# Second layer of a two-layer decoder step: output gate and SiLU gate as float32r products by feature, in a ring of three weight tiles

## The chip, the cores and the metric

The kernel runs on one core of one Trainium2 chip, as one launch. The metric is the device time of that launch in microseconds; the median of the runs is taken.

## The reference

One inference step of two layers on 512 prompt tokens and 8 sample tokens of width 1024. Layer 0 is attention. Layer 1, which the change touches, is an mLSTM layer of width 2048 in 4 heads of 512:

```python
xm, og, z = jnp.split(h @ w_in, 3, axis=-1)
xc = silu(conv_b + sum(xpad[:, j:j + T] * conv_w[j] for j in range(4)))
q = headwise(xc, w_q); k = headwise(xc, w_k); v = headwise(xm, w_v)
...
hc, C, n, m = mlstm_chunkwise(q, k * (M_HEAD_DIM ** -0.5), v, i_pre, f_pre, C0, n0, m0)
hc = hc * sigmoid(og)
hn = ((hc - mu) * rsqrt(var + EPS)) * out_g
out = (hn + skip * xc) * silu(z)
return x + out @ w_out, C, n, m, new_buf
```

`headwise` multiplies blocks of four features. The prompt starts from an empty memory. Each of the 8 sample rows carries a memory C of 512 x 512 for each head, which is read, scaled, given a rank-one update (`k` times `v`), written back, and multiplied by that row's `q`. The result is float32, and C, n, m of prompt and sample are outputs too.

## The kernel before

The launch is a sequence of stages with a barrier between them: layer 0, then `build_conv_and_gates` (columns of `xm`, the convolution, the i and f gates, and the z columns of head 0), then `build_mlstm` (the four heads), then `build_out` (the output product). Tokens are `TOK` = 520 (512 + 8); activations by feature are tiles of 128 features x 520 tokens, taken in two halves of 260 columns.

In the earlier stages a float32 product is written as three float32r products: `columns` (L1393) multiplies a weight tile of 1024 x 128, split into a high part (cast on ScalarE, `cast_w`, L1145) and a low part (subtracted on GpSimd, L1232), by the split activations. It issues 2 halves x 8 blocks x 3 products = 48 matmuls of 260 columns for a tile (L1400).

In `build_mlstm` every engine runs its own program in order; semaphores are the only coupling. A head on TensorE (`head`, L2125) is, in this order:

- `qk` (L2016): q and k by feature, 128 x 260 float32, into four banks `col_ps`, copied out by ScalarE;
- `by_token` (L2023): q and k rows of the 8 sample tokens (L2029, x 16), then v by token for 4 prompt blocks and the sample block;
- `turned_k` (four transposes a block) and `scores`; VectorE takes them out (`decayed`, `weigh`);
- `out_gate` (L2065): the output gate by token, float32, 8 matmuls of 512 columns for each of 4 blocks and 8 for the sample, from a weight tile `wg` of 2 MB; ScalarE takes the tanh;
- `sample_q` (L2052), once for each sample row b = 0..7: four matmuls against the updated state pieces 2b and 2b+1; b = 0..3 stand between the out gates, 4 after the second `values`, 5 after the last, 6 and 7 among `prompt_state`;
- `values` (L2077, scores by v), `prompt_state` (L2099), `sample_sum` (L2094);
- four tiles of `z` of the next head (L2001, 16 float32 matmuls of 260 columns each, L2007), with the transposes `turned_h` of the finished head between them.

A state piece is 512 KB; there are 16 in a head and four buffers. SyncE loads a piece (`load_state`), ScalarE makes the rank-one update `outer` (L1745) from a broadcast v row, VectorE adds it (`new_state`, L1884), TensorE multiplies (`sample_q`), SyncE stores. A buffer is loaded again when its store has landed and TensorE is done with it. On VectorE, `norm_h` (L1888) takes a block of `values` out, multiplies it by the gate and makes the statistics; `scale_h` normalises; `mix_in` (L1927) adds the skip and multiplies by silu(z). VectorE's order in a head sets when each piece is ready: `new_state` for b = 0..4, `norm_h` 0 and 1, `new_state` 5, and so on. `tok_ps` is two banks used in turn, each freed by ScalarE or VectorE (`TOK_TURNS`). GpSimd issues the weight loads (`load_og`, `load_z`), takes the power for the normalisation, and scales `xc` by the skip (L1657). The loads of `xm` and `xc` of the next head also stand in its program. Heads 1 and 2 run in a hardware loop.

In `build_conv_and_gates`, VectorE copies the gate weights of a head to `w_now` (`share`, L1292) before its fourth column, and TensorE's `gates` (L1416) wait for that copy.

## Time and profile before

| | us |
|---|---|
| median of 3 runs (1176.36 to 1183.04) | 1178.82 |
| the profiled execution | 1177.59 |
| its span, first to last instruction | 1175.9 |
| TensorE busy in the span | 1067.4 (91%) |
| VectorE busy | 628.5 (53%) |
| ScalarE busy | 365.1 (31%) |
| GpSimd busy | 225.1 (19%) |

`build_mlstm` begins on TensorE at 575.4 us of the span and ends at 1068.7; the output stage ends the span. Shares of the whole span are averages over stages with different limits. "x" counts records; a float32 matmul leaves two, a float32r matmul one. What stands in brackets behind an instruction is the idle time of its engine before it and what ended that.

### The profile page before, as it was taken

The page shows a single profiled execution, that of the slowest core. Times are in us where ns is not written, and L with a number is a line of the kernel's source. Part 1 is how long each engine was busy: PE and PEld are TensorE (multiplying, and loading weights), DVE is VectorE, ACT ScalarE, POOL GpSimd, SP SyncE. Part 2 cuts the span into 40 slices and gives each one's busy share as a digit, 9 for nine tenths or more (in the row PEclk, how much of TensorE's full clock was granted, in tenths as well). Part 3 has the DMA queues.
Part 4 walks back from the last instruction along what each step waited for, and adds up shares of the span by engine and source line. Part 5 has one row for each costly group of instructions (what it writes and reads, how often), then busy time and mean ns, then how long its engine had stood idle before and what let it go on. Part 6 is the DMA issues. An engine that isn't in the chain of part 4 may idle for free. (4 is left out here: it accounts for less than half of the span.)

```text
span 1175.9 us, 15514 instructions
## 1 busy us (share of the span) xinstructions
PE 1067.4 (91%) x5316; PEld 712.8 (61%) x5316; DVE 628.5 (53%) x1006; ACT 365.1 (31%) x669; POOL 225.1 (19%) x168
## 2 busy tenths in 40 slices
PE   5899999996797579799799999999999999996998
PEld 3677777774343369688654486347744685443776
DVE  4655555556286569787354543464345444456432
ACT  4434444333000033232434205430433124422310
POOL 5433443411010043333210111010200101010000
PEclk9999999998898779899899999999999999998999
DMA  8232223344675444345339941897249922983221
GB/s 242 72 87 67 65 73 90 90 162 161 233 255 194 114 69 156 128 156 189 136 128 324 360 107 43 279 326 210 78 167 341 281 74 72 325 302 145 72 72 73
DMA packets 145991, 191.53 MB, mean 163 GB/s; under 512 B 23714, under 2 KB 87058, under 8 KB 144366
## 3 DMA queue, kind: packets, MB, share of 16 engines
q1 hardware_dynamic: 130782, 157.05, 41.6%
q0 software_dynamic: 5808, 24.35, 6.3%
q10 hardware_dynamic: 9344, 9.39, 2.4%
q8 instruction: 34, 0.56, 0.2%
q14 instruction: 23, 0.19, 0.1%
HBM read 135.66 MB, written 55.22 MB: 162 GB/s over the span
## 5 line engine op out<-in xcount | busy, mean ns | idle before, releaser
L1884 DVE SCALAR_TENSOR_TENSOR state<-state,s_all,outer 128x1024 f32<-128x1024 f32 x64 | 81.3, 1283 | 105.3 <-DMA state<-in_state_C 76.9
L2073 PE MATMUL tok_ps<-w_og,hT 128*128 128x512 f32 (+1 forms) x320 | 121.5, 598 | 0.0
L629 PE MATMUL pj<-w_hi_a,h_hi_a 128*128 128x512 f32 x256 | 106.4, 416 | 5.4 <-POOL w_lo_a L454 5.4
L1745 ACT ACTIVATE outer<-v_bcast,k_cols 128x512 f32<-128x512 f32 x128 | 81.8, 710 | 92.1 <-DMA v_bcast<-keep_v_rows 90.5
L629 PE MATMUL pj<-w_lo_a,h_hi_a 128*128 128x512 f32 x256 | 101.3, 396 | 0.0
L629 PE MATMUL pj<-w_hi_a,h_lo 128*128 128x512 f32 x256 | 101.0, 395 | 0.0
L454 POOL TENSOR_TENSOR w_lo_a<-w_in,w_hi_a 128x1024 fp32r<-128x1024 f32 x32 | 77.9, 2457 | 89.0 <-ACT w_hi_a L329 49.9
L2073 PEld LDWEIGHTS tok_ps<-w_og,hT 128*128 128x128 f32 (+1 forms) x320 | 48.7, 169 | 70.1 <-issue 64.6
L1400 PE MATMUL xm_ps<-h_hi_c,w_col_hi 128*128 128x260 f32 x304 | 88.3, 291 | 0.0
L2007 PE MATMUL col_ps<-hT,shared 128*128 128x260 f32 x384 | 86.7, 384 | 0.0
L1400 PE MATMUL xm_ps<-h_hi_c,w_col_lo 128*128 128x260 f32 x304 | 86.7, 285 | 0.0
L1400 PE MATMUL xm_ps<-h_lo_c,w_col_hi 128*128 128x260 f32 x304 | 86.6, 285 | 0.0
L2007 PEld LDWEIGHTS col_ps<-hT,shared 128*128 128x128 f32 x384 | 72.0, 190 | 13.1 <-issue 2.6
L939 PE MATMUL out_ps<-w_in,oT 128*128 128x512 f32 (+1 forms) x160 | 68.0, 711 | 6.7 <-DVE x L858 4.4
L1232 POOL TENSOR_TENSOR w_col_lo<-shared,w_col_hi 128x1024 fp32r<-128x1024 f32 x20 | 50.0, 2504 | 86.0 <-ACT w_col_hi L1148 85.8
L1400 PEld LDWEIGHTS xm_ps<-h_hi_c,w_col_hi 128*128 128x128 f32 x304 | 58.2, 192 | 7.4 <-issue 6.1
L629 PEld LDWEIGHTS pj<-w_hi_a,h_hi_a 128*128 128x128 f32 x256 | 48.1, 188 | 19.7 <-POOL w_lo_a L454 7.2
L2103 PE MATMUL tok_ps<-v_m,shared 128*128 128x512 f32 x128 | 59.0, 604 | 0.6 <-DVE og L1908 0.6
L1400 PEld LDWEIGHTS xm_ps<-h_lo_c,w_col_hi 128*128 128x128 f32 x304 | 58.1, 191 | 0.0
L1400 PEld LDWEIGHTS xm_ps<-h_hi_c,w_col_lo 128*128 128x128 f32 x304 | 58.0, 191 | 0.0
L629 PEld LDWEIGHTS pj<-w_hi_a,h_lo 128*128 128x128 f32 x256 | 48.1, 188 | 11.9 <-issue 1.4
L629 PEld LDWEIGHTS pj<-w_lo_a,h_hi_a 128*128 128x128 f32 x256 | 48.0, 188 | 11.4
(304 smaller groups left out, 1842.9 us busy)
## 6 DMA issues: line engine op xcount, KB each, us to landing
state<-in_state_C SPq DMA_DIRECT2D x64, 512.0 KB, 5.6
out_C_sample<-state SPq DMA_DIRECT2D x64, 512.0 KB, 6.4
w_in<-in_a_w_in SPq DMA_DIRECT2D x64, 256.0 KB, 4.4
shared<-in_m_w_in SPq DMA_DIRECT2D x20, 512.0 KB, 4.0
k_pages<-in_cache_k SPq DMA_DIRECT2D x16, 512.0 KB, 7.6
w_og<-in_m_w_in POOLq DMA_DIRECT2D x4, 2048.0 KB, 11.8
v_bcast<-keep_v_rows SPq DMA_DIRECT2D x32, 256.0 KB, 6.5
shared<-in_m_w_in POOLq DMA_DIRECT2D x12, 512.0 KB, 5.2
```

The costliest lines, as they stand in the source:

```text
L454: nc.gpsimd.tensor_tensor(w_lo[:, j, k], w[:, j, k], w_hi[:, j, k].bitcast(F32), ALU.subtract).then_inc(w_split, 1)
L629: last = nc.tensor.matmul(pj[:, t % 2, :], a, b[:, j, k, :, :].rearrange("p m d -> p (m d)"), start=(k == 0 and n == 0), stop=(k == KT - 1 ...
L939: last = nc.tensor.matmul(out_ps[out, g % 2, :], c.oT[:, h, t * P:t * P + p], wo[:, h, n * 512:(n + 1) * 512], start=(h < sums), stop=(h > ...
L1232: nc.gpsimd.tensor_tensor(w_lo[:, f], w[:, f], w_hi[:, f].bitcast(F32), ALU.subtract).then_inc(w_split, 1)
L1400: last = nc.tensor.matmul(xm_ps[:, 2 * (f % 2) + s, 0:HALF], a[:, f, k, :], b[:, k, cols], start=(k == 0 and n == 0), stop=(k == KT - 1 an ...
L1745: last = nc.scalar.activation(outer[:, g, d, :], vb[:, b % 2, :], ACT.Copy, scale=kc[:, 2 * g + d, b:b + 1])
L1884: nc.vector.scalar_tensor_tensor(out=state[:, k % 4], in0=state[:, k % 4], scalar=s_all[:, 0, ds(h, 1), b], in1=outer[:, g], op0=ALU.mult, ...
L2007: last = nc.tensor.matmul(col_ps[:, u % 4, 0:HALF], wz[:, f % 2, k, :], c.hT[:, k, s * HALF:(s + 1) * HALF], start=(k == 0), stop=(k == KT ...
L2073: last = nc.tensor.matmul(tok_ps[out, u % 2, :], c.hT[:, k, t * P:t * P + p], wg[:, k, :], start=(k < sums), stop=(k >= KT - sums))
L2103: last = nc.tensor.matmul(tok_ps[:, u % 2, :], kd[:, s, d * P:(d + 1) * P], v[:, s, :], start=(s == 0), stop=(s == NT - 1))
```

## The change

The output gate is now made by feature, like z, and both are three float32r products (`column`). Eight tiles of 128 columns a head, four of the gate and four of z of the next head, go through a ring of three buffers: load on GpSimd's queue, cast on ScalarE, low part on GpSimd, 48 matmuls on TensorE. The gate comes out by feature, its tanh is kept in `gate_f`, and five turns of transposes (`turned_gate`) bring it to token order. The q, k and v rows of the 8 sample tokens of the next head are made in this head (`prepare`) from columns kept in `xs`, so q and k are now 512 wide. VectorE makes the first state piece pair of the next head before that head begins, and SyncE's loads run on over the border. The loops are written out. In the conv stage `w_now` and `share` are gone, two small instructions a column keep `xs`, and ScalarE casts the activations in place for the later products.

```diff
 # TensorE, build_mlstm
-            def z(h, f):
-                pe.wait_ge(z_in[f % 2], 16 * (2 * h + f // 2 + 1))
+            def column(h, i):
+                n = TILES * h + i
+                pe.wait_ge(w_split, n + 1)
                 for s in range(2):
-                    u = Z + 2 * f + s
+                    u = OG + 2 * i + s
                     free_col(h, u)
                     for k in range(KT):
-                        last = nc.tensor.matmul(col_ps[:, u % 4, 0:HALF], wz[:, f % 2, k, :],
-                                                c.hT[:, k, s * HALF:(s + 1) * HALF], start=(k == 0), stop=(k == KT - 1))
+                        for j, (a, b) in enumerate(((w_hi, c.h_hi), (w_hi, c.h_lo), (w_lo, c.h_hi))):
+                            last = nc.tensor.matmul(col_ps[:, u % 4, 0:HALF], a[n % RING][:, k, :],
+                                                    b[:, k, s * HALF:(s + 1) * HALF], start=(k == 0 and j == 0),
+                                                    stop=(k == KT - 1 and j == 2))
+            def sample_row(h, n, dst):
+                for f in range(FH):
+                    last = nc.tensor.matmul(dst[:, f * P:(f + 1) * P], c.xs[:, n // 2, h * FH + f, :], blk[:, n, f, :],
+                                            start=True, stop=True)
+            def sample_cols(h, dst):
+                for j, n in enumerate((1, 0)):
+                    for f in range(FH):
+                        at = (j * FH + f) * DEC
+                        last = nc.tensor.matmul(dst[:, at:at + DEC], blk[:, n, f, :], c.xs[:, 0, h * FH + f, :],
+                                                start=True, stop=True)
+            def turned_gate(h, t):
+                u = OGT + t
+                free_tok(h, u)
+                if t == 0:
+                    pe.wait_ge(*col_count(h, Z - 1))
+                for f in range(FH):
+                    last = nc.tensor.transpose(tok_ps[0:p, u % 2, f * P:(f + 1) * P], gate_f[:, f, t * P:t * P + p], c.ident[:])
...
+            for h in range(M_HEADS):
+                if h:
+                    pe.wait_ge(xm_in, 16 * h)
+                for t in range(NT):
+                    values_of(h, t)
+                if h:
+                    sample_q(h, 1)
+                    pe.wait_ge(xc_in, 16 * h)
                 for n in range(2):
                     for f in range(FH):
                         qk(h, n, f)
                 for t in range(NT):
                     turned_k(h, t)
                 for s in range(NT):
                     scores(h, s)
+                column(h, 0)
+                if h == 0:
+                    sample_q(h, 0)
+                    sample_q(h, 1)
+                sample_q(h, 2)
+                column(h, 1)
+                sample_q(h, 3)
+                prepare(h + 1)
+                column(h, 2)
+                sample_q(h, 4)
+                column(h, 3)
+                sample_q(h, 5)
+                for t in range(TT):
+                    turned_gate(h, t)
                 for t in range(NT):
                     values(h, t)
                     if t == 1:
-                        sample_q(h, 4)
-                sample_q(h, 5)
+                        sample_q(h, 6)
                 for d in range(FH):
                     prompt_state(h, d)
                     if d == 1:
-                        sample_q(h, 6)
-                sample_q(h, 7)
+                        sample_q(h, 7)
                 sample_sum(h)
...
+                column(h, FH)
                 turned_h(h, 0)
                 turned_h(h, 1)
+                sample_q(h + 1, 0)
+                column(h, FH + 1)
 # VectorE, build_mlstm
+                new_state(h, 4)
+                new_state(h, 5)
                 norm_h(h, 0)
                 norm_h(h, 1)
-                new_state(h, 5)
+                new_state(h, 6)
...
+                if more:
+                    z(h, 0)
+                    z(h, 1)
+                mix_in(h, 0)
+                scale_h(h, NT)
+                mix_in(h, 1)
+                if more:
+                    new_state(h + 1, 0)
 # VectorE, mix_in
+                for f in range(FH):
+                    last = nc.vector.scalar_tensor_tensor(out=xc[:, f, cols], in0=tok_ps[:, (HT + t) % 2, f * P:f * P + p],
+                                                          scalar=gain(0, h)[:, f:f + 1], in1=xc[:, f, cols],
+                                                          op0=ALU.mult, op1=ALU.add)
 # GpSimd, build_mlstm
+                nc.gpsimd.tensor_tensor(w_lo[n % RING], w_raw[n % RING], w_hi[n % RING].bitcast(F32),
+                                        ALU.subtract).then_inc(w_split, 1)
...
+                if h < LAST:
+                    load_tile(n0 + 7)
+                    load_tile(n0 + 8)
+                    split_tile(n0 + 7)
+                    load_tile(n0 + 9)
+                    split_tile(n0 + 8)
+                    pool.wait_ge(toks_dve, PER["dve"] * (h + 1))
+                    pool.dma_start(xc[:], io.xc_keep[h + 1]).then_inc(xc_in, 16)
+                    load_tile(n0 + 10)
 # build_conv_and_gates, TensorE and VectorE
-                    pe.wait_ge(now_ready, h + 1)
+                    pe.wait_ge(now_ready, 1)
...
+                    nc.vector.tensor_copy(c.xs[:, 1, ds(h * FH + f, 1), :].rearrange("p a b -> p (a b)"), xm[:, f, S0:S0 + DEC])
```

TensorE around `values`, first before (head 0, from the fourth sample row on; `sn_ps` rows are `sample_q`, `tok_ps<-v_m,xm_head` are `values`, `tok_ps<-v_m,shared` are `prompt_state`):

```order
L2061 MATMUL sn_ps<-state,q_mask 32x512 x4
L2087 MATMUL q_ps<-one_col,xm_head 128x1 x10
L2090 MATMUL tok_ps<-v_m,xm_head 128x512 x3
L2061 MATMUL sn_ps<-state,q_mask 32x512 x4
L2090 MATMUL tok_ps<-v_m,xm_head 128x512 x7
L2061 MATMUL sn_ps<-state,q_mask 32x512 x4
```

and now the same place:

```order
L2180 MATMUL tok_ps<-ident,scr 8x128 x4
L2191 MATMUL q_ps<-one_col,xm_head 128x1 x10
L2194 MATMUL tok_ps<-v_m,xm_head 128x512 x3
L2168 MATMUL sn_ps<-state,q_mask 8x512 x4
L2194 MATMUL tok_ps<-v_m,xm_head 128x512 x7
L2207 MATMUL tok_ps<-v_m,shared 128x512 x4
```

The `sample_q` between the second and third `values` was that of row 4 and is now that of row 6.

VectorE at the same place, before: ten pieces (rows 0 to 4), then `norm_h` of block 0 begins:

```order
L1884 SCALAR_TENSOR_TENSOR state<-state,s_all,outer 128x1024 x10
L1899 SCALAR_TENSOR_TENSOR rd<-q_ps,em_col 128x4
L1900 TENSOR_TENSOR rd<-q_ps,rd 128x4
L1901 RECIPROCAL rd<-rd 128x4
L1902 TENSOR_SCALAR rd<-rd 128x4
L1908 SCALAR_TENSOR_TENSOR og<-og,tok_ps 128x512
```

and now the second half of it, `norm_h` of block 1 and what follows:

```order
L1960 SCALAR_TENSOR_TENSOR og<-og,tok_ps 128x512
L1963 BN_STATS stats<-og 128x6
L1964 BN_AGGR mv<-stats 128x2
L1966 TENSOR_SCALAR var<-mv,rd 128x1
L1967 TENSOR_SCALAR var<-var 128x1
L1940 SCALAR_TENSOR_TENSOR state<-state,s_all,outer 128x1024 x2
```

The two pieces of row 6 stand behind `norm_h` of blocks 0 and 1.

VectorE in the z part of a head, now (`gated<-scr,col_ps` is `z`, the rows on `xc_head` and the `gated` behind them are one `mix_in`):

```order
L1890 SCALAR_TENSOR_TENSOR gated<-scr,col_ps 128x260 x2
L1984 SCALAR_TENSOR_TENSOR xc_head<-tok_ps,vec,xc_head 128x128 x4
L1989 SCALAR_TENSOR_TENSOR gated<-xc_head,gated 128x4x128
L1973 TENSOR_TENSOR rd_s<-rd_s,rstd_ln 8x1
L1974 TENSOR_SCALAR og<-og,mv,rd_s 8x512
L1984 SCALAR_TENSOR_TENSOR xc_head<-tok_ps,vec,xc_head 128x128 x4
L1989 SCALAR_TENSOR_TENSOR gated<-xc_head,gated 128x4x128
L1940 SCALAR_TENSOR_TENSOR state<-state,s_all,outer 128x1024 x2
```

The pieces of row 0 of the next head come behind two `z` and two `mix_in`; before, no piece stood in this part.

## Rows read from the trace of the kernel before

**Rows 1.** Busy time by stretch, head 1: engine, busy us, records; granted clock, DMA share.

```profile
705.00:834.00 129.00, 126.54 (x537) 74.95 (x535) 59.23 (x106) 41.32 (x80) 13.78 (x16) 0.99 0.66 206
```

**Rows 2.** Costliest groups of the page: records, busy us, mean ns, idle before.

```profile
L2073 PE MATMUL tok_ps<-w_og,hT 128*128 128x512 f32 (+1 forms) x320 | 121.5, 598 | 0.0
...
L2007 PE MATMUL col_ps<-hT,shared 128*128 128x260 f32 x384 | 86.7, 384 | 0.0
```

**Rows 3.** Busy time of L1400 alone in one tile's stretch of the conv stage.

```profile
541.50:547.30 5.80, 5.77 (x48) 5.77 (x48) 1.00 1.06 370
```

**Rows 4.** Timeline of PE, head 1: start us, duration us, line, operation, records.

```profile
712.55 1.91 PE L2029 MATMUL tok_ps<-blk,xc_head 128*8 128x128 f32 x16
...
719.18 1.39 PE L2041 MATMUL tok_ps<-ident,kT_m 128*128 128x128 f32 x8
...
785.78 0.95 PE L2110 MATMUL q_ps<-one_col,shared 128*128 128x1 f32 x8
...
810.79 1.04 PE L2121 MATMUL tok_ps<-ident,og 128*128 128x128 f32 x8
```

**Rows 5.** Timeline of ACT, head 1: two copies of v out of PSUM.

```profile
715.59 0.59 ACT L1722 COPY v_m<-tok_ps 128x512 f32<-128x512 f32 x1 [0.50 <-PE tok_ps L2029]
716.49 0.59 ACT L1722 COPY v_m<-tok_ps 128x512 f32<-128x512 f32 x1 [0.31 <-PE tok_ps L2029]
```

**Rows 6.** Timeline of PE: waits in heads 0 and 1, in brackets.

```profile
639.86 2.82 PE L2090 MATMUL tok_ps<-v_m,xm_head 128*128 128x512 f32 x6
...
767.58 4.52 PE L2090 MATMUL tok_ps<-v_m,xm_head 128*128 128x512 f32 x6
...
802.72 1.02 PE L2097 MATMUL tok_ps<-sn,sum 128*8 128x512 f32 x2 [0.93 <-DVE sn L1964]
```

**Rows 7.** Groups by line and form: all products of the sample rows.

```profile
L2061 PE MATMUL sn_ps<-state,q_mask 128*32 128x512 f32 x256 | 37.3, 606 | 2.1 <-DVE state L1884 2.0
```

**Rows 8.** Timeline of DVE, head 1: normalisation of block 0 begins; first piece behind it.

```profile
769.23 0.16 DVE L1899 SCALAR_TENSOR_TENSOR rd<-q_ps,em_col 128x4 f32<-128x4 f32 x1 [2.14 <-PE tok_ps L2090]
...
774.80 1.29 DVE L1884 SCALAR_TENSOR_TENSOR state<-state,s_all,outer 128x1024 f32<-128x1024 f32 x1
```

**Rows 9.** Timeline of DVE, head 1: z, a mix_in, scale_h, the next mix_in.

```profile
811.51 0.42 DVE L1829 SCALAR_TENSOR_TENSOR gated<-th_z,col_ps 128x260 f32 x1 [2.97 <-ACT th_z L1707]
811.86 0.68 DVE L1932 TENSOR_TENSOR mix<-tok_ps,gain_now 128x512 f32<-128x512 f32 x1
...
814.02 0.14 DVE L1923 TENSOR_TENSOR rd<-rd,rstd_ln 8x1 f32<-8x1 f32 x1
...
814.66 0.68 DVE L1932 TENSOR_TENSOR mix<-tok_ps,gain_now 128x512 f32<-128x512 f32 x1
```

**Rows 10.** Transfers: KB each, median us from issue to landing.

```profile
state<-in_state_C SPq DMA_DIRECT2D x64, 512.0 KB, 5.6
out_C_sample<-state SPq DMA_DIRECT2D x64, 512.0 KB, 6.4
...
v_bcast<-keep_v_rows SPq DMA_DIRECT2D x32, 256.0 KB, 6.5
...
xc_head<-keep_xc_keep POOLq DMA_DIRECT2D x3, 1040.0 KB, 5.2
```

**Rows 11.** Timeline of PE: a wait in layer 0's output product.

```profile
322.89 37.03 PE L939 MATMUL out_ps<-w_in,oT 128*128 128x512 f32 x80 [4.39 <-DVE x L858]
```

**Rows 12.** Busy time by stretch around that wait (PEclk: 0.50 is 1.2 GHz).

```profile
323.00:326.00 3.00, 3.00 (x4) 1.39 (x5) 2.96 (x2) 0.00 (x0) 0.00 (x0) 0.50 0.28 111
...
329.00:332.00 3.00, 3.00 (x9) 1.33 (x8) 2.96 (x3) 0.00 (x0) 0.00 (x0) 1.00 0.76 236
```

**Rows 13.** Waits of the conv stage: total us, times, longest.

```profile
PE gate_ps L1432 <- DVE w_now L1296: 8.8, 3, 6.2
```

**Rows 14.** Timeline of DVE, conv stage: a 128x8 instruction.

```profile
506.84 2.43 DVE L1268 TENSOR_SCALAR conv_half<-st,vec 128x8 f32 x1
```

**Rows 15.** Timeline of POOL, conv stage: a split at the same time.

```profile
506.86 2.39 POOL L1232 TENSOR_TENSOR w_col_lo<-shared,w_col_hi 128x1024 fp32r<-128x1024 f32 x1 [4.12 <-ACT w_col_hi L1148]
```

More of the change, by code:

```diff
@@ L1175, in _ @@
             take_rows(0)
-            with act.Fori(1, M_HEADS) as h:
+            for h in range(1, M_HEADS):
                 head(h)
@@ L1194, in _ @@
             z_columns(0)
+            act.wait_ge(h_split, KT)
+            for k in range(KT):
+                last = nc.scalar.copy(c.h_hi[:, k, :], c.hT[:, k, :])
             z_columns(1)
@@ L1227, in _ @@
             pool.wait_ge(zeroed, 7)
-            with pool.Fori(0, COLUMNS // FH) as i:
+            for i in range(COLUMNS // FH):
                 for f in range(FH):
@@ L1445, in _ @@
                 project(1, f)
-            with pe.Fori(1, M_HEADS - 1) as h:
+            for h in range(1, M_HEADS - 1):
                 for f in range(FH):
@@ L1609, in _, with load_state @@
-            for k in range(3):
-                load_state(0, k)
-            head(0)
-            with sp.Fori(1, M_HEADS - 1) as h:
-                head(h)
-            head(M_HEADS - 1, last=True)
+                return arr[b, h].rearrange("(g d p) e -> p g d e", g=2, p=P)[:, g]
+            def load_state(i):
+                h, k = divmod(i, PIECES)
+                if i >= 4:
+                    sp.wait_ge(st_out[i % 4], 16 * (i // 4))
+                    sp.wait_ge(sn_used, i - 3)
+                sp.dma_start(state[:, i % 4], half(io.state_C, h, k)).then_inc(st_in[i % 4], 16)
@@ L1942, in head @@
+            sample_n(0)
+            dve.wait_ge(consts, 9)
+            for h in range(M_HEADS):
+                more = h < LAST
                 diagonal(h)
-                sample_columns(h)
-                sample_n(h)
+                if h:
+                    new_state(h, 1)
                 for t in range(NT):
@@ L2023, in by_token @@
-            def by_token(h, u, n, t):
-                src = xm if n == 2 else xc
-                p = rows(t)
+                u = (Q, K)[n] + f
+                free_col(h, u)
+                if h == 0 and u == 2:
+                    pe.wait_ge(rows0_taken, 1)
+                if h == 0 and u == 3:
+                    pe.wait_ge(kq_ready, 1)
+                nc.tensor.matmul(col_ps[:, u % 4, :], blk[:, n, f, :], xc[:, f, 0:SEQ], start=True,
+                                 stop=True).then_inc(cols_done, 1)
```

716 lines of the change are left out of this document (377 added, 339 removed).

## Prediction

> **What bounds the kernel now.** I read the busy time by stretch first. In the stage of the four heads TensorE is busy 126.54 of 129 us while VectorE has 59 and ScalarE 41, at a granted clock of 0.99 [rows 1]: the stage lasts as long as TensorE's instructions and TensorE's waits, and nothing else has to be priced unless TensorE waits for it. The costliest groups then show what those instructions are: the output gate (L2073) 121.5 us and z (L2007) 86.7 us, both float32 [rows 2]. Last come the timelines, to see how few waits there are and what stands behind whom on VectorE. So the sum is: TensorE's work removed and added, waits that go, waits that come. It is made against the profiled execution, 1177.6 us, which lies 1.2 us below the median of the runs.
>
> **TensorE's work.** The gate and z go: 208.2 us. There come 28 tiles (4 heads of 4 gate tiles, 3 of 4 z tiles) of 48 float32r matmuls of 260 columns. The conv stage has the same form: 48 of them fill 5.77 us, weight loads as full as products [rows 3]. 28 x 5.77 = 161.6, so **-46.6 us**. The Trainium skill ("FP8 and Floating Point Precision", TensorE Precision Notes) counts four passes for a true float32 product, so three products would cost three quarters of a z tile's 7.2 us, 5.4; by that the tiles would take 9.8 us less and the forecast would be 1204. The measured form decides.
>
> The gate must be turned: 20 transposes of 128 columns a head at 1.39/8 = 0.174 us [rows 4], 3.5 us, **+13.9** for four heads. Sample rows: the q and k rows (1.91 us for 16 records [rows 4], so 0.119 a record) and the sample block of v (8 records, 0.95) go, 11.4 us in all; there come 12 such matmuls (2.87 us) and 8 with a moving operand of 8 columns, which I price at the weight-bound 0.95/8 a record [rows 4], 16 records, 1.9 us. Four times 4.8, and one 512-column matmul at the start (0.9): 20.0, net **+8.6**. The q and k products shrink from 520 to 512 columns: nothing. Work: **-24.1**.
>
> **Waits that go.** `sample_sum` waited 0.93 for the last row's copy [rows 6]; now that row is done a good way earlier: 4 x 0.93 = 3.7. The first two `values` took 4.52 us against 2.82 in head 0 [rows 6]: a tok_ps bank that ScalarE freed late; heads 1 to 3 read alike, 3 x 1.7 = 5.1. State waits were 2.0 in total [rows 7]. **-10.8**.
>
> **Waits that come.** Each follows from two in-order queues.
>
> *Row 6 between the values (4 heads).* VectorE now has the normalisation of blocks 0 and 1 ahead of row 6's pieces, and TensorE asks for row 6 right after the second `values`. The normalisation begins 0.13 us after the first `values` ends, and from there to the first piece behind it was 5.57 us, the piece itself 1.29 [rows 8]. So the first piece is ready at 7.0, the second at 8.2, and after half a turn (1.17 a turn [rows 7]) TensorE goes on at 8.8. Unhindered it would be there at 1.88 (two thirds of 2.82) + 1.17 = 3.05. Wait 5.7; x 4 = **+22.8**. Behind it on TensorE stand the other `values` and `prompt_state`, that is everything.
>
> *Row 0 of the next head among the z tiles (3 borders).* After the first z tile VectorE has z, `mix_in` 0, `scale_h`, `mix_in` 1, then the pieces. The tile ends at 810.79 [rows 4]; z was done at 811.86, a `mix_in` took 2.16 and `scale_h` 0.64 [rows 9]. The new `mix_in` has four small instructions out of PSUM in place of two of 0.68; no row shows them, and between 1.4 and 2.2 I take 1.85, nearer to the old one. 1.07 + 1.85 + 0.64 + 1.85 + 1.29 = 6.7 for the first piece, 7.9 for the second, 8.5 until TensorE goes on, against 1.04 [rows 4] + 1.17 = 2.2. Wait 6.3; x 3 = **+18.9**. Second tile, and through it the head's end, are late.
>
> *Rows 0 to 2 in head 0.* They now stand together behind the first gate tile; before, 8 us of gate lay between each. Row 2 uses row 0's buffers. Counted from the end of the scores: first piece updated at 1.7, store 6.4, load 5.6 [rows 10], update 1.3: about 15.2; the second 1.4 later and half a turn: 17.2. TensorE alone: 5.77 + 3 x 1.17 = 9.3. **+7.9**.
>
> *Small ones.* `turned_k` waits for the last copy of k, 0.59 [rows 5] and two hand-overs, 0.8, since no sample rows stand between: 3.2. The gate's turns go at ScalarE's pace of 0.90 [rows 5] against 0.70: some 0.9 a head, 3.6. The load of `xc` stands on GpSimd behind the split of the second-to-last tile; by 5.2 us to landing [rows 10] it comes some 1.2 us late at 3 borders, 3.6. Head 0's first copies stand on ScalarE behind a cast that awaits a load: 1.5. Sum **+11.9**; ends 0 and 20.
>
> **The clock.** In layer 0 a wait of 4.39 us [rows 11] was followed by work at a granted clock of 0.50, that is 1.2 GHz, and three microseconds later it was 1.00 again [rows 12]. The eight long waits (4 + 3 + 1) are longer than that one. Some 3 to 4 us of work at half speed cost 1.5 to 2; I take 1.5 each, **+12.0**; ends 0 (the clock holds) and 18.
>
> **Conv stage.** The waits for `w_now`, 8.8 us, go [rows 13], but VectorE is late there anyway and gets 32 small instructions; one such took 2.43 us beside a split [rows 14, 15]. Between -8.8 and +3 I take **-2**, nearest to VectorE's own pace.
>
> ScalarE's 28 casts and GpSimd's 28 splits cost nothing: 41 and 14 us of 129 [rows 1], with the tiles two ahead of TensorE but at the borders; without that cover a tile would add a load, a cast and a split, near 9 us.
>
> **Sum.** -24.1 - 10.8 + 22.8 + 18.9 + 7.9 + 11.9 + 12.0 - 2 = +36.6; 1177.6 + 36.6 = **1214 us**, slower by 3%. A measurement of this kernel tells 0.5% (5.9 us) from no change.
>
> **The rivals.**
>
> *The clock holds.* The waits are broken by the half turn for the first piece, and short transposes stand before the border's. Then +24.6: **1202**. Against it: the 4.39 us wait was enough [rows 11, 12]. Chance 0.22.
>
> *Splits block VectorE.* In the conv stage a 128x8 instruction lasted as long as the split beside it [rows 14, 15]. If a split falls on the VectorE chain in each of the seven waits (rows 6 and 0), each grows by 2.2: +15, **1229**. For it: 28 more splits. Against it: in the order of GpSimd none is due there; at row 6 it waits for the normalisation, at the border for the tile. The Trainium skill ("SBUF — State Buffer", Who interferes with whom) says that a GpSimd instruction that reads SBUF and a VectorE instruction with two SBUF inputs exclude each other for the whole instruction; the state update is one of those. Chance 0.13.
>
> *The pieces are there in time (faster).* If VectorE got to the pieces of rows 6 and 0 before TensorE asks, at both places 41.7 us and seven drops of the clock, 10.5, fall away: **1162**. It decides at the point where VectorE's chain from the bank's release to the second piece takes less than 3 us; the rows show 7 and more, and nothing in the order lets it begin sooner. Chance 0.09.
>
> *Half of it.* With both waits half as long and the clock steady, 1214 - 21 - 12: **1181**, no change. Chance 0.06.
>
> *It streams, but wins nothing.* The pieces of the next head do come before the border, yet TensorE had lost only 2.0 us to state [rows 7]. That is in the forecast, not beside it.
>
> **How the numbers follow.** The forecast keeps 0.50. Faster is the third rival, 0.09; no change the fourth, 0.06; slower 0.85. The range 1186 to 1234 reaches down over the steady clock with the small waits at nothing, and up over most of the splits' case.
>
> **What would show it.** Right: by-line waits of TensorE for VectorE's state update near 40 us in total, a head of some 133 us instead of 129, granted clock below 0.95 in the heads, tiles of 5.8 us. Wrong: if TensorE passes row 6 or row 0 with under 2 us idle, the chain on VectorE was misread; if tiles take far from 5.8 us, the work was; if the conv stage ends over 5 us earlier, that term.

## The result and the profile after

The changed kernel takes 1213.4 us (median of 4 runs, 1211.2 to 1213.7), the kernel before 1178.2 beside it: ratio 1.0288, 95% interval 1.027 to 1.0306. It is slower by 2.9%; the forecast was 1214. The profiled execution took 1211.2 us, its span 1209.5, against 1177.6 and 1175.9 before.

The page's first part (busy time, share of the span, records):

```profile
PE 1066.2 (88%) x6038; PEld 765.1 (63%) x6038; DVE 622.8 (51%) x1050; ACT 400.0 (33%) x705; POOL 302.9 (25%) x208
```

Busy time by stretch in head 1, from its first product to that of head 2, the row that answers to [rows 1]:

```profile
725.19:861.66 136.47, 124.37 (x732) 88.26 (x731) 57.51 (x110) 50.33 (x88) 36.29 (x28) 0.92 0.60 195
```

The head lasts 136.5 us, where it lasted 129. TensorE is idle for 12.1 of them at a mean granted clock of 0.92; before it was idle for 2.5 at 0.99. The waits of TensorE in the heads' stretch (waited for, us in total, times, longest) name the place:

```profile
PE sn_ps L2168 <- DVE state L1940: 38.8, 10, 7.1
...
PE tok_ps L2145 <- ACT kT_m L1748: 3.1, 4, 0.8
PE tok_ps L2120 <- ACT staged L1802: 2.7, 3, 0.9
```

The first row had been 2.0 us [rows 7]. Its ten waits stand at the three forecast places. TensorE's timeline shows them in head 0 (rows 1 and 2), then in head 1 (row 6 between `values`, row 0 behind the border's first turns):

```profile
607.94 1.03 PE L2168 MATMUL sn_ps<-state,q_mask 128*8 128x512 f32 x4 [0.79 <-DVE state L1940]
616.06 1.88 PE L2168 MATMUL sn_ps<-state,q_mask 128*8 128x512 f32 x4 [7.08 <-DVE state L1940]
618.59 1.88 PE L2168 MATMUL sn_ps<-state,q_mask 128*8 128x512 f32 x4 [0.65 <-DVE state L1940]
...
788.67 2.39 PE L2191 MATMUL q_ps<-one_col,xm_head 128*128 128x1 f32 x20
790.92 4.48 PE L2194 MATMUL tok_ps<-v_m,xm_head 128*128 128x512 f32 x6
798.85 3.08 PE L2168 MATMUL sn_ps<-state,q_mask 128*8 128x512 f32 x8 [3.45 <-DVE state L1940]
801.86 0.84 PE L2194 MATMUL tok_ps<-v_m,xm_head 128*128 128x512 f32 x1
...
839.86 2.98 PE L2168 MATMUL sn_ps<-state,q_mask 128*8 128x512 f32 x8 [5.51 <-DVE state L1940]
```

What VectorE did ahead of the wait for row 6 in head 1:

```profile
792.07 0.16 DVE L1955 SCALAR_TENSOR_TENSOR rd<-q_ps,em_col 128x4 f32<-128x4 f32 x1 [8.23 <-PE tok_ps L2194]
...
797.51 2.48 DVE L1940 SCALAR_TENSOR_TENSOR state<-state,s_all,outer 128x1024 f32<-128x1024 f32 x2
```

It had been idle for 8.23 us. Then it normalised two blocks for 5.4 us, and only then updated the two pieces that TensorE waited for; in ScalarE's timeline their outer products were done at 791.85.

The time by place, from the starts of TensorE's instructions. The forecast's column has its terms put where they fall, a sample row that changes place counted at 1.0 us:

| place, all heads together | forecast | measured |
|---|---|---|
| head's start to first gate tile | +5.6 | +4.6 |
| gate tiles with their sample rows | -3.4 | +11.7 |
| the gate's turns | +17.5 | +12.6 |
| row sums, first `values`, row 6 | +23.7 | +23.5 |
| other `values` to the z tiles | -13.7 | -18.0 |
| z tiles, row 0, turns of h | +8.9 | +9.6 |
| heads, in sum (496.3 to 540.2) | +38.6 | +43.9 |
| conv stage (142.7 to 131.8) | -2 | -10.9 |

Two lines are far off: the gate tiles cost 15.1 us more than forecast, and the conv stage 8.9 less. The gate's turns and the other `values` came 4.9 and 4.3 below their terms, and together the four misses cancel to 3 us. That the sum came out so close is in this part luck.

### The profile page after: what moved, and what is told of

Same layout as the page of the kernel before. It is cut to its first block and busy times, and to the rows that moved or that the text cites. A ratio compares the mean times of both kernels' runs of the same rounds, so it can differ in the third digit from the quotient of the medians.

```text
span 1209.5 us, 15983 instructions
## 1 busy us (share of the span) xinstructions
PE 1066.2 (88%) x6038; PEld 765.1 (63%) x6038; DVE 622.8 (51%) x1050; ACT 400.0 (33%) x705; POOL 302.9 (25%) x208
## 5 line engine op out<-in xcount | busy, mean ns | idle before, releaser
L2084 PE MATMUL col_ps<-h_hi,ring_hi 128*128 128x260 f32 x448 | 133.7, 298 | 0.0
L2084 PE MATMUL col_ps<-low,ring_hi 128*128 128x260 f32 x448 | 130.4, 291 | 0.0
L2084 PE MATMUL col_ps<-h_hi,ring_lo 128*128 128x260 f32 x448 | 130.3, 291 | 0.0
L2084 PEld LDWEIGHTS col_ps<-h_hi,ring_hi 128*128 128x128 f32 x448 | 89.2, 199 | 16.3 <-issue 16.3
L2084 PEld LDWEIGHTS col_ps<-low,ring_hi 128*128 128x128 f32 x448 | 89.0, 199 | 0.0
L2084 PEld LDWEIGHTS col_ps<-h_hi,ring_lo 128*128 128x128 f32 x448 | 88.4, 197 | 0.0
L2168 PE MATMUL sn_ps<-state,q_mask 128*8 128x512 f32 x256 | 52.5, 704 | 38.8 <-DVE state L1940 38.8
L1395 PE MATMUL xm_ps<-low,w_col_hi 128*128 128x260 f32 x304 | 86.0, 283 | 0.0
L1646 POOL TENSOR_TENSOR ring_lo<-ring_raw,ring_hi 128x1024 fp32r<-128x1024 f32 x28 | 66.3, 2368 | 30.9 <-ACT ring_hi L1735 30.8
L1639 POOL DMA_DIRECT2D ring_raw<-in_m_w_in x28 | 25.5, 911 | 188.3 <-PE col_ps L2084 188.3
```

The lines of the kernel that those rows point to most:

```text
L1395: last = nc.tensor.matmul(xm_ps[:, 2 * (f % 2) + s, 0:HALF], a[:, f, k, :], b[:, k, cols], start=(k == 0 and n == 0), stop=(k == KT - 1 an ...
L1639: pool.dma_start(w_raw[n % RING], w_view[:, :, at:at + P]).then_inc(w_in[n % RING], 16)
L1646: nc.gpsimd.tensor_tensor(w_lo[n % RING], w_raw[n % RING], w_hi[n % RING].bitcast(F32), ALU.subtract).then_inc(w_split, 1)
L2084: last = nc.tensor.matmul(col_ps[:, u % 4, 0:HALF], a[n % RING][:, k, :], b[:, k, s * HALF:(s + 1) * HALF], start=(k == 0 and j == 0), sto ...
L2168: last = nc.tensor.matmul(sn_ps[QUADS[f], :], qm[:, h % 2, f, DEC * b:DEC * (b + 1)], state[:, i % 4, d, :], start=(b == 0), stop=(b == DE ...
```

## The experiments

All are edits of the changed kernel but one. "Stage" is the heads' stretch in the profile, from TensorE's first instruction there to the output's first product; it is compared beside the medians, because the layers ahead of it begin the heads anywhere between 565.1 and 572.9 us in the executions of the changed kernel and its edits. It is one execution each: where two kernels have the same heads, it differs by 0.7 us (changed, shared copy back) and 1.5 us (before, conv part alone).

| run | median, us | ratio to before, 95% interval | stage, us |
|---|---|---|---|
| before | 1178.2 | | 496.3 |
| changed | 1213.4 | 1.0288 (1.027 to 1.0306) | 540.2 |
| row 6 first | 1190.3 | 1.0088 (1.0066 to 1.0111) | 513.7 |
| row 0 later | 1192.0 | 1.0097 (1.0062 to 1.0132) | 517.5 |
| wide columns | 1219.7 | 1.0332 (1.0293 to 1.0372) | 545.1 |
| shared copy back | 1222.5 | 1.0373 (1.0326 to 1.0419) | 539.5 |
| head 0 spread | 1211.8 | 1.026 (1.023 to 1.0289) | 534.7 |
| wide columns, cast later | 1205.6 | 1.0224 (1.0188 to 1.0261) | 527.8 |
| wide ones | 1215.3 | 1.0292 (1.026 to 1.0324) | 536.5 |
| three orders | 1167.2 | 0.986 (0.9808 to 0.9913) | 492.8 |
| conv part alone, on before | 1169.8 | 0.9921 (0.9893 to 0.995) | 497.8 |
| five orders | 1158.7 | 0.9817 (0.9793 to 0.9842) | 483.9 |
| five and wide columns | 1156.7 | 0.979 (0.9763 to 0.9817) | 482.7 |
| five, all wide | 1155.9 | 0.9793 (0.9759 to 0.9827) | 481.0 |

### Row 6's pieces ahead of the normalisation

```diff
+                new_state(h, 6)
                 norm_h(h, 0)
                 norm_h(h, 1)
-                new_state(h, 6)
                 scale_h(h, 0)
```

> Edit: on VectorE row 6's two pieces stand ahead of the normalisation of blocks 0 and 1; TensorE's order is as in the changed kernel. Order theory: the wait of 3.44 us at row 6 exists because of that order alone (the outer product was ready 5.7 us before VectorE came to the piece), so from the end of the second `values` (795.40 in head 1) to the end of row 6 it takes some 1.2 us in place of 6.46; the normalisation begins 1.6 us later, which the other `values` feel in part: 4 x (5.3 - 1 to 2) = 13 to 17 us less, near 1198. Rival, the chain on VectorE: blocks 0 to 3 and the two pieces are the same work in any order, and `values` 2 and 3 need the normalised bank: then the wait only moves behind row 6 and the time stays within 5 us of 1213.

The stage lost 26.5 us, more than the expected 13 to 17. VectorE's timeline, head 1:

```profile
785.66 2.51 DVE L1940 SCALAR_TENSOR_TENSOR state<-state,s_all,outer 128x1024 f32<-128x1024 f32 x2 [6.83 <-ACT outer L1776]
788.09 0.15 DVE L1955 SCALAR_TENSOR_TENSOR rd<-q_ps,em_col 128x4 f32<-128x4 f32 x1
```

TensorE's timeline there:

```profile
785.94 4.50 PE L2194 MATMUL tok_ps<-v_m,xm_head 128*128 128x512 f32 x6
790.37 1.04 PE L2168 MATMUL sn_ps<-state,q_mask 128*8 128x512 f32 x8
791.35 1.12 PE L2194 MATMUL tok_ps<-v_m,xm_head 128*128 128x512 f32 x2
```

The pieces now fill idle time, the wait is gone, and from the row sums to the second part of `values` it takes 7.7 us in place of 13.2 in heads 0 to 2 (in head 3, where the clock held, 6.0). That is 23.5 of the 26.5. The normalisation's later start cost nothing; the expectation allowed 1 to 2 us a head for it.

### Row 0 behind the second z tile

```diff
                 turned_h(h, 1)
-                sample_q(h + 1, 0)
                 column(h, FH + 1)
+                sample_q(h + 1, 0)
```

> Edit: on TensorE row 0 of the next head is asked for after the second z tile in place of before it; VectorE's order stays. Order theory: the second piece is updated at about 840.9 in head 1, and a tile of 6 us in front of the request covers that: the stretch from 834.35 to 842.77 (8.4 us, 1.0 us of it products) loses 5.5 us of waiting and 1.9 us of products that ran slowly: 3 x 6 to 7.4 = 18 to 22 us less, near 1193. Rival, later is also later: row 0 frees its state buffers 6 us later, so the load of row 2 and the first copies of the next head move; then half comes back as waits at row 2 or at the start of the head, 8 to 12 us less.

The stage lost 22.7 us, as the order theory has it. TensorE passes row 0 at the second border with no wait:

```profile
837.12 1.96 PE L2168 MATMUL sn_ps<-state,q_mask 128*8 128x512 f32 x8
```

Head 1's z part shrank from 34.2 to 27.4 us. The rival's later waits did not come at row 2 (5.9 us in place of 7.1) or at the heads' starts. But the gate's turns now waited 7.0 us for ScalarE's copies, 1.7 before this edit; the wide columns below show why.

### The clock at the sample's columns

The forecast counted falls of the clock behind long waits alone, and none here. Behind the 16 records that make q and k as columns, with 8 moving columns each, the gate tile took 8.6 us in heads 1 and 2 and 7.5 in head 0, in place of 6.0. TensorE's timeline of the changed kernel, head 1:

```profile
763.98 1.93 PE L2111 MATMUL tok_ps<-blk,sample_cols 128*8 128x128 f32 x24
766.80 2.48 PE L2120 MATMUL tok_ps<-sample_cols,blk 128*128 128x8 f32 x16 [0.90 <-ACT staged L1802]
```

Its busy time by stretch there (us; PE, PEld, DVE, ACT, POOL busy; granted clock; DMA share; GB/s):

```profile
764.00:766.00 2.00, 1.91 (x28) 1.39 (x23) 0.00 (x0) 1.47 (x2) 0.86 (x2) 1.00 1.06 409
766.00:769.00 3.00, 2.20 (x16) 2.20 (x16) 0.00 (x0) 2.96 (x6) 1.87 (x1) 0.84 1.00 361
769.00:772.00 3.00, 3.00 (x15) 3.00 (x15) 2.36 (x7) 0.81 (x2) 0.00 (x0) 0.50 0.60 206
...
775.00:778.00 3.00, 3.00 (x27) 2.61 (x29) 0.00 (x0) 0.37 (x2) 0.00 (x1) 1.00 0.95 220
```

The only idle time there is 0.90 us, yet the clock is at 0.50, 1.2 GHz, for nearly 6 us of dense products.

```diff
-                        last = nc.tensor.matmul(dst[:, at:at + DEC], blk[:, n, f, :], c.xs[:, 0, h * FH + f, :],
-                                                start=True, stop=True)
+                        xs = c.xs[:, 0, h * FH + f, :].unsqueeze(1).broadcast_to([P, WIDE, DEC])
+                        last = nc.tensor.matmul(dst[:, at:at + WIDE * DEC], blk[:, n, f, :], xs, start=True, stop=True)
```

(VectorE reads the first 8 of each 64 results.)

> Edit: the 8 products that make a head's q and k as columns (L2120) read the 8 sample columns eight times over, 64 moving columns in place of 8, and the first 8 of each result are used; nothing else changes. What it is for: the granted clock fell from 1.00 to 0.50 during these products (766.8 to 769.1 in head 1) and the tile behind them took 8.57 us in place of 6.0. Theory A, products with few columns bring the clock down: with 64 columns the clock stays at 1.00, the products take 1.9 us in place of 2.48 and the tile 6.0: 3.1 us in heads 1 and 2, some 2 to 3 in head 0, 8 to 9 us less, near 1205. Theory B, the wait of 0.90 us for ScalarE's copy ahead of them does it: the wait stays, and nothing changes (within 2 us).

Theory A holds for the clock and fails for the time. The tiles took 6.0 us in heads 0 to 2 with the same wait of 0.9 us ahead, but the stage grew by 4.9. (The clock can hold with 8 columns too; the last section counts the places.) ScalarE's timeline shows what the slower tile had covered:

```profile
793.02 1.04 ACT L1736 CAST ring_hi<-ring_raw 128x1024 fp32r<-128x1024 f32 x1 [2.55 <-DMA ring_raw<-in_m_w_in]
793.97 1.07 ACT L1753 COPY og<-tok_ps 128x512 f32<-128x512 f32 x2
```

TensorE's timeline shows what it cost:

```profile
775.34 2.00 PE L2123 MATMUL tok_ps<-sample_cols,blk 128*128 128x64 f32 x16 [0.90 <-ACT staged L1803]
...
794.60 1.14 PE L2182 MATMUL tok_ps<-ident,scr 128*128 128x128 f32 x8 [2.56 <-ACT og L1753]
```

The cast of a tile that nobody needs yet waits for its load, and the copies of the gate's turns stand behind it on ScalarE. So the next run moves that cast as well:

```diff
-                cast_tile(n0 + 5)
                 for t in range(TT):
                     take(h, OGT + t, og[0:rows(t), t, :], rows(t))
+                cast_tile(n0 + 5)
                 outer_of(h, 6)
```

> Edit: the 64 moving columns of the earlier run, and on ScalarE the cast of the second z tile is moved behind the copies of the gate's turns. In the earlier run the clock held at 1.00 and the tile took 5.98 us, but the gate's turns then waited 2.6 to 3.1 us for a copy that stood behind that cast, which awaited its load (7 us after the issue at 783.4), and what followed ran slowly. Theory A, that load was the whole of what ate the gain: the gate's turns wait 0.5 us again, and the stage of the heads is 8 to 9 us shorter than the changed kernel's 540.2, that is 531 to 533. Theory B, the clock falls a little later whatever was gained: the products of one column or the first `values` run at half speed in its place, and the stage stays at 537 to 543.

The stage is 12.4 us shorter than the changed kernel's, a little more than theory A's 8 to 9, and 17.3 shorter than with wide columns alone. The turns wait 0.24 and 0.19 us again. No run moves the cast alone, so how the 12.4 us divide between it and the columns is not shown.

### Wide ones

```diff
-        one = m.sb("one_col", [P, 1])
+        one = m.sb("one_col", [P, ONES])
-                            nc.tensor.matmul(q_ps[:, r:r + 1], st[:, s, r * P:(r + 1) * P], one[:], start=(s == 0),
+                            nc.tensor.matmul(q_ps[:, r * ONES:(r + 1) * ONES], st[:, s, r * P:(r + 1) * P], one[:], start=(s == 0),
```

(The 16 products behind `prompt_state` and the reads of the results change likewise.)

> Edit: the column of ones that gives the row sums (20 products L2191 ahead of `values`, 16 behind `prompt_state`) is 64 columns wide, and the first of each 64 results is used; nothing else. What it is for: the first three products of `values` took 4.3 to 4.5 us in all heads against 2.82 in head 0 of the kernel before, and the granted clock went from 1.00 to 0.50 right behind the 20 products. Theory A, products with few columns bring the clock down: with 64 columns the first `values` take 2.8 us, row 6 is no later than VectorE's pieces let it be (its wait grows by what is won), and the other `values` behind it take 6.3: 0 to 8 us less, stage of the heads 532 to 540. Theory B, the gate's short turns with their waits do it: `values` stays at 4.4.

Again A for the clock: the first `values` took 2.79 us in all four heads, where the changed kernel took 4.3 to 4.5. And again nothing for the time (ratio 1.0292 against 1.0288; the stage is 3.7 us shorter), since row 6 then waits longer:

```profile
793.45 2.79 PE L2195 MATMUL tok_ps<-v_m,xm_head 128*128 128x512 f32 x6
800.83 3.08 PE L2169 MATMUL sn_ps<-state,q_mask 128*8 128x512 f32 x8 [4.59 <-DVE state L1941]
```

The kernel before has the same fall of the clock at this place; the forecast had read it as a bank that came free late. Its busy time by stretch, head 1:

```profile
765.00:768.00 3.00, 3.00 (x25) 2.53 (x22) 1.28 (x1) 0.03 (x1) 0.93 (x1) 1.00 0.82 256
768.00:771.00 3.00, 3.00 (x5) 1.28 (x4) 1.51 (x6) 2.33 (x4) 0.00 (x0) 0.52 0.92 305
```

### The conv stage: shared copy back, and the conv part alone

```diff
                 for f in range(FH):
+                    if f == FH - 1 and h > 0:
+                        share(h)
...
-                    pe.wait_ge(now_ready, 1)
+                    pe.wait_ge(now_ready, h + 1)
...
-                        last = nc.tensor.matmul(gate_ps[QUADS[2 * n + s], 0:HALF], w_eff[:, n, h * FH + f, :],
+                        last = nc.tensor.matmul(gate_ps[QUADS[2 * n + s], 0:HALF], w_now[:, n, f, :],
```

> Edit: in the conv stage VectorE again copies a head's gate weights into one shared tile, and TensorE's gates wait for that copy; the loops stay written out and the sample columns stay on VectorE. Theory A, the waits for that copy (8.8 us in three places before) were the stage's price: the last gates end 8 to 10 us later than in the changed kernel, and the time is 1221 to 1223. Theory B, the stage won its 10 us because its loops are written out: the time stays within 2 us of 1213.

The second run makes the opposite edit in the kernel before: loops written out, `w_now` and `share` gone.

```diff
-            with dve.Fori(1, M_HEADS) as h:
-                chain.enter(h - 1, FH * 3)
-                head(h)
-                chain.leave(M_HEADS - 1)
+            for h in range(M_HEADS):
+                head(h)
...
-                        last = nc.tensor.matmul(gate_ps[QUADS[2 * n + s], 0:HALF], w_now[:, n, f, :],
+                        last = nc.tensor.matmul(gate_ps[QUADS[2 * n + s], 0:HALF], w_eff[:, n, h * FH + f, :],
```

> Edit on the kernel before: in the conv stage the loops are written out and TensorE's gates read their weights in place, without VectorE's copy into a shared tile (the change's part there, without the sample columns); layer 0, the heads and the output stay. Theory A, the waits for the copy (8.8 us) are the price: the stage is 8 to 10 us shorter and the time 1168 to 1171. Theory B, part of the stage's gain came with the sample columns' place or other parts of the change: under 5 us, above 1174. It also tells what the heads of the change are worth: a version with the ring pays only by what it lies below this one.

Busy time from the layer's normalisation to the last gates, the kernel before:

```profile
411.70:554.40 142.70, 126.55 (x1025) 115.54 (x1025) 116.12 (x171) 47.58 (x86) 52.59 (x27) 0.92 0.48 144
```

The changed kernel:

```profile
411.90:543.70 131.80, 124.25 (x1027) 113.84 (x1029) 117.98 (x199) 49.79 (x92) 54.43 (x27) 0.94 0.52 152
```

With the copy back:

```profile
410.30:550.70 140.40, 127.82 (x1025) 116.69 (x1025) 118.96 (x203) 51.49 (x94) 56.46 (x27) 0.91 0.49 145
```

TensorE's wait for that copy (us in total, times, longest):

```profile
PE gate_ps L1436 <- DVE w_now L1303: 5.9, 3, 4.9
```

The conv part alone, on the kernel before:

```profile
409.80:541.80 132.00, 125.37 (x1029) 114.89 (x1032) 116.08 (x167) 47.46 (x86) 54.60 (x27) 0.94 0.51 150
```

The copy with its waits is worth 8.6 us (131.8 to 140.4); written-out loops without it bring 10.7 in the kernel before, with no sample columns added. Its ratio of 0.9921 is about 9 us. Theory A holds both times. The stage lost more than TensorE's own wait: VectorE's wait for ScalarE's copies of `xm` was 7.2 us before and 6.5 with the copy back, and 0.7 and 1.2 us without the copy (changed kernel, conv part alone).

### Head 0's rows one place later

```diff
                 if h == 0:
                     sample_q(h, 0)
                     sample_q(h, 1)
-                sample_q(h, 2)
+                else:
+                    sample_q(h, 2)
                 column(h, 1)
-                sample_q(h, 3)
+                sample_q(h, 2 if h == 0 else 3)
```

(Rows 3, 4 and 5 of head 0 likewise move behind the third tile, the fourth, and the gate's turns.)

> Edit: in head 0 TensorE asks for row 2 behind the second gate tile, row 3 behind the third, row 4 behind the fourth, row 5 behind the gate's turns; rows 0 and 1 stay behind the first tile, heads 1 to 3 stay. Order theory: in the changed kernel head 0 spent 15.1 us from 605.27 to 620.40 on three rows that need 3.1, and the tile behind them took 7.93 in place of 6.0; with a tile between the use of row 0's buffers and the request for row 2 the 7.08 us wait and the slow tile go, while each later row may wait 0 to 2 us: 6 to 12 us less, near 1204. Rival, the buffers' round trip (store 5.5, load 6.6) binds all of head 0: each wait comes back at rows 3 to 6, and the time stays within 4 us of 1213. For the comparison the stage of the heads in the profile counts, 540.2 us in the changed kernel.

The stage lost 5.5 us, just under the expected 6 to 12. The 7.08 us wait went, and smaller ones came, in TensorE's timeline of head 0:

```profile
622.31 1.03 PE L2168 MATMUL sn_ps<-state,q_mask 128*8 128x512 f32 x4 [1.71 <-DVE state L1940]
624.87 1.03 PE L2168 MATMUL sn_ps<-state,q_mask 128*8 128x512 f32 x4 [1.53 <-DVE state L1940]
...
630.58 0.61 PE L2120 MATMUL tok_ps<-sample_cols,blk 128*128 128x8 f32 x4 [1.97 <-ACT staged L1802]
```

The medians (1211.8 and 1213.4) cannot tell this from nothing. The profile alone speaks for it: head 0, where the edit is, took 155.1 us in place of 160.1 (160.0 with the shared copy, whose heads are the changed kernel's).

### The orders together

Three orders are the edits of row 6, row 0 and head 0.

> Edit: three orders together: row 6's pieces ahead of the normalisation on VectorE, row 0 of the next head behind the second z tile on TensorE, rows 2 to 5 of head 0 one place later. Order theory: the stage of the heads was 540.2 us in the changed kernel, 513.7 with the first edit and 517.5 with the second; the gains add, as they lie at different places: 540.2 - 26.5 - 22.7 - 6 to 12 = 479 to 485, below the 496.3 of the kernel before, and with the conv stage's 10 us the time is 1150 to 1160, faster than before by 2%. Rival, one chain: what the first gives the second takes again (VectorE or the buffers' round trip bounds the head at some 128 us), and the stage stays above 495, the time above 1170.

The stage fell to 492.8, below the kernel before, and the time by 1.4%; that is between the theories' numbers. It lost 47.4 us, where the three edits alone lost 54.7 in sum: most of the gains add up, and a wait of the gate's turns behind the cast takes 5 us of them (waits of TensorE in the heads):

```profile
PE tok_ps L2180 <- ACT og L1752: 6.6, 8, 2.7
PE sn_ps L2168 <- DVE state L1940: 4.8, 5, 1.6
```

The five orders add the cast's later place, and this:

```diff
-            cast_tile(0)
             for h in range(M_HEADS):
                 n0 = TILES * h
                 for t in range(NT):
                     take(h, V + t, v[:, t, :], P)
+                if h == 0:
+                    cast_tile(0)
```

> Edit: the three orders of the earlier run (stage of the heads 492.8 us) and two on ScalarE: the cast of the second z tile behind the copies of the gate's turns, and the first cast of head 0 behind the first four copies of v. In the three-orders run the gate's turns waited 2.6 and 2.75 us in heads 1 and 2 behind that cast, with 2 to 5 us of slow work after it, and head 0 began with a wait of 2.77. Order theory: 4.4 us of turns' waits, 2.3 us at the start and 2 to 4 us of slow work go: stage 482 to 486, time 1155 to 1160. Rival, the cover is gone: the cast comes late for the z tiles then, and TensorE waits there for the split: stage 488 to 493.

483.9 us, within the expected 482 to 486, and 1158.7 us, 1.8% below the kernel before. The waits left in the heads:

```profile
PE sn_ps L2169 <- DVE state L1941: 4.0, 4, 1.5
PE tok_ps L2146 <- ACT kT_m L1748: 3.1, 4, 0.8
```

The last two runs add the wide columns, and then the wide ones.

> Edit: the five orders, and the sample's q and k columns by products of 64 moving columns in place of 8. Where the clock falls at those products (7.5 us tile in head 0 of the three-orders run, 6.0 in heads 1 and 2 there, 8.6 in the changed kernel) the tile takes 6.0: 1.5 to 7 us less than the five orders alone, stage 477 to 484. Rival, the clock's loss only moves to the next place of short products (the gate's turns, the one-column products): within 2 us of the five orders.

> Edit: as the run with wide sample columns, and the column of ones 64 wide too. With 64 columns alone the first `values` took 2.79 us in place of 4.4, but row 6 waited as much longer; now row 6's pieces are there in time, so the 1.6 us show: 4 x 1.6 = 6 us less than with wide sample columns alone, stage 471 to 479, time near 1148. Rival, VectorE's normalisation is next: the other `values` wait for its banks (in the run with wide ones alone they took 7.7 us in place of 6.4), and less than 2 us is left.

The stage falls by 1.2 and 1.7 us, and the medians' intervals overlap. For the columns this does not decide: 1.2 us less is the rival's, and 482.7 lies in the other theory's range too. Two gate tiles won 3.0 us, and head 3's row sums and first `values` lost 1.6 of them to a fall of the clock there. For the ones the rival holds. The first `values` took 2.79 us in every head of the last run and 4.52 in three heads of the five orders, and still the second part of `values` begins 5.6 us behind the first in head 1 of both, because the bank it needs is freed by VectorE's normalisation. TensorE's timeline with the five orders, head 1:

```profile
768.13 4.52 PE L2195 MATMUL tok_ps<-v_m,xm_head 128*128 128x512 f32 x6
...
773.72 1.55 PE L2195 MATMUL tok_ps<-v_m,xm_head 128*128 128x512 f32 x3
```

With all wide, head 1:

```profile
769.58 2.79 PE L2198 MATMUL tok_ps<-v_m,xm_head 128*128 128x512 f32 x6
...
775.16 1.13 PE L2198 MATMUL tok_ps<-v_m,xm_head 128*128 128x512 f32 x2 [0.38 <-DVE og L1964]
```

What makes VectorE late there is in its timeline and in GpSimd's, same run and head:

```profile
770.25 3.46 DVE L1944 SCALAR_TENSOR_TENSOR state<-state,s_all,outer 128x1024 f32<-128x1024 f32 x2 [7.78 <-ACT outer L1778]
769.06 2.36 POOL L1648 TENSOR_TENSOR ring_lo<-ring_raw,ring_hi 128x1024 fp32r<-128x1024 f32 x1 [4.08 <-ACT ring_hi L1737]
```

The cast in its later place stands ahead of row 6's outer products on ScalarE (0.95 us), and its split then falls on the first of row 6's pieces, which took 2.26 us in place of 1.28. In head 3, which has no such cast and split, the pair took 2.51 us and the second part begins 3.7 us behind the first. By these rows the moved cast and its split eat in heads 1 and 2 what the wide ones win in head 3; no run tests that.

## Why the prediction was right, and where not

*The new waits: right, and for the reason given.* State waits were 38.8 us against "near 40", though the forecast's own three terms (22.8, 18.9 and 7.9) add up to 49.6. VectorE's normalisation ahead of row 6 took 5.4 us against 5.57. Row 6 with its clock and the first `values` came to 23.5 against 23.7, the border to 9.6 against 8.9. At row 6 the terms missed and their sum held: TensorE was idle there for 13.8 us in place of 22.8, for the first `values` ended 1.7 us later than forecast, and the row itself took 3.1 us in place of 1.0, as the clock fell and its second piece came 1.2 us behind the first. Heads 1 and 2 lasted 136.5 us, not "some 133". The runs that change only one queue's order gave 26.5 and 22.7 us of stage back, so VectorE's order at row 6 and TensorE's at row 0 are the cause, as forecast. "The pieces are there in time" became true only when the orders were changed.

*Conv stage: the step failed.* "Between -8.8 and +3 I take -2, nearest to VectorE's own pace" was wrong: it measured -10.9, and the text's own test (over 5 us earlier) fired. VectorE was busy for 116 of 142.7 us before and 118 of 131.8 after, more work in less time, so its pace had not been the limit. With `share` TensorE waited for VectorE's copy, and VectorE then for ScalarE's copies of `xm`, which in the code wait for those gates; with it gone both waits went. The value lies 2.1 us beyond even the lower end, which was TensorE's wait alone.

*Gate tiles: three terms too small.* The forecast put +8.9 us on head 0's tiles and rows and got 15.6. There the round trip of row 0's buffers ended later than worked out: the first piece of row 2 came at 616.06, 16.7 us behind the scores in place of 15.2, the second 2.5 behind it in place of 1.4 (the four times named for the first add up to 15.0, not 15.2), and then the products ran at half the clock: the next tile took 7.9 us, and the one behind the sample's columns 7.5. In heads 1 and 2 it put -2.5 and got +1.15: 3.1 us of each miss is the clock behind the sample's columns, which no term had, and 0.9 the wait for ScalarE's copy inside them. A tile lies 5.92 us behind the last in place of 5.77 [rows 3], for 28 tiles 4 us. The estimate of 5.4 from the Trainium skill's four passes ("FP8 and Floating Point Precision", TensorE Precision Notes) does not agree with the trace.

*Old waits: one misread, one too small.* The 1.7 us of the first `values` were put down to a bank that ScalarE freed late. The windows show the clock in its place, before and after, so the 5.1 us did not go: the first `values` still took 4.3 to 4.5 us. That cost nothing, since it only shortened the wait for row 6 behind them. In return the waits for state cost the kernel before more than the 2.0 us of idle time in [rows 7]: from 779.23 to 782.24 one row took 3.0 us in place of 1.0, and the same row lost 2.6 and 1.4 us in heads 0 and 3. That is the better part of the -18.0 against -13.7.

*The gate's turns: dearer in the forecast.* 2.7 us a head for 20 transposes, not 3.5, and 0.43 of waits, not 0.9.

*The clock: it fell where it was looked for, and in places where it was not.* At the row 0 wait it stood at 0.50 and was back within 4 us of the wait's end. Busy time by stretch, changed kernel, head 1:

```profile
839.86:841.00 1.14, 1.14 (x6) 0.15 (x8) 1.05 (x1) 0.00 (x0) 0.00 (x0) 0.50 0.33 124
...
844.00:845.00 1.00, 1.00 (x11) 1.00 (x10) 0.00 (x0) 0.00 (x0) 0.00 (x0) 1.00 1.05 408
```

So "the clock holds" did not come true. The model for it in layer 0 was read too short: between the two stretches of [rows 12] lies 326 to 329 us at 0.70, so about 5 us, not 3, ran at half speed there.

*Splits block VectorE: real, but not on the path of the changed kernel.* One `mix_in` product in each of heads 0 to 2 lasts 2.4 us beside a split, and 0.69 without one; four of the 64 state pieces took 2.3 to 2.5 us in place of 1.3. VectorE's timeline, head 1:

```profile
837.82 0.69 DVE L1989 SCALAR_TENSOR_TENSOR gated<-xc_head,gated 128x512 f32<-128x512 f32 x1
850.91 2.43 DVE L1989 SCALAR_TENSOR_TENSOR gated<-xc_head,gated 128x512 f32<-128x512 f32 x1
```

GpSimd's timeline there:

```profile
850.40 2.39 POOL L1646 TENSOR_TENSOR ring_lo<-ring_raw,ring_hi 128x1024 fp32r<-128x1024 f32 x1 [0.25 <-ACT ring_hi L1735]
```

The `mix_in` product reads two operands from SBUF, and the trace agrees with the Trainium skill ("SBUF — State Buffer", Who interferes with whom). In the waits of rows 6 and 0 the pair of pieces took 2.48 us, undisturbed. With five orders a split does fall on row 6's first piece (above). No run took the splits away.

The heads' part of the change is worth its place: with five orders mended the stage is 483.9 us, against 497.8 in the kernel before with the conv part alone, and the time is 11 us lower (1158.7 and 1169.8). The gain of TensorE's work was there all along; the orders of three in-order queues hid it.

## What to carry to other kernels

Before work is streamed over a border, write down for each in-order queue what stands ahead of the piece that another engine waits for: here one moved line of VectorE's order was worth 26 us of the stage, and the piece's inputs had been ready 5.7 us early. A copy that one engine makes and another waits for can hold up both, so price its removal by the waits in the trace (5.9 us on TensorE here, for 8.6 of the stage) and not by the pace of the busier engine. When a step is made shorter, look for the load that it covered: 2.6 us won in a tile came back as 2.6 us in front of the gate's turns, until the cast was moved too, and the moved cast then stood in front of row 6's outer products.

## What the runs showed of the hardware

TensorE's granted clock often fell to 0.50 behind products with very few moving columns though the engine was hardly idle. Behind 8 columns the next tile took 7.2 us or more in 18 of 24 places (three a run, in the changed kernel and seven edits), behind 64 in 2 of 12; in both of those, in head 0, a wait of 1.9 us stood right ahead of the products, where it was 0.9 in the others. Behind 20 products of one column the first `values` took over 4 us in 25 of 40 places (four a run, in the changed kernel and nine edits), behind 64 columns in 0 of 8; in four of the 25 the row sums themselves already took 4.3 to 4.4 us in place of 2.4, so there the clock had fallen ahead of them. In the kernel before it was 3 of 4 places, and 1 of 4 in the conv part alone, whose heads are the same. Why the clock held in the other places stays open. So products of few columns go with the fall, but do not settle it. Making such products wider cost next to nothing by itself (20 of them 2.44 us in place of 2.39), and where VectorE's chain is next it also won nothing.

A VectorE instruction with two SBUF operands that began while a GpSimd split ran ended only behind the split: a product of `mix_in` took 2.43 us in place of 0.69, a state piece 2.26 in place of 1.28.
